# Turning and weighing the attention probabilities half a tick after their scores instead of a whole tick

## The chip, the cores and the metric
The kernel runs on one core of one Trainium2 chip. The metric is the device time of one execution in microseconds (us). A core has five engines that run their own instruction streams and meet by semaphores: TensorE (PE), VectorE (DVE), ScalarE (ACT), GpSimd (POOL) and SyncE (SP), which issues the DMAs here.

## The reference
Two layers of a hybrid decoder block on one sequence of 512 tokens, width 1024. Cut to what matters:

```
for l in range(2):
    h = rms_norm(x, norm1_g[l]) * (1 + sc1) + sh1
    z, xbc, dt, q, k, v, gate_s, gate_a = split(h @ w_in[l])
    y_ssm = mamba2_branch(z, xbc, dt, ...) @ w_ssm_out[l]
    y_att = diff_attention_branch(q, k, v, ...) @ w_attn_out[l]
    x = x + g1 * ((sigmoid(gate_s) * y_ssm + sigmoid(gate_a) * y_att) @ w_out[l])
    x = x + g2 * (square(relu(norm2(x) @ w_ff1[l])) @ w_ff2[l])
```

The attention has 8 heads. Each head has two sets of scores over 64 channels, with rotary embedding on q and k; a causal softmax is taken of each, and the weights are `pr[0] - lam * pr[1]`. These multiply the values (128 wide), and the head's output is normalised (`rms_norm(o, subln_g)`). Everything is float32.

## The kernel before
Every large product is made in three TensorE passes on a high and a low part (`w_hi`, `w_lo`, `h_hi`, `h_lo`): lines 553 to 555, or 576 to 578 where tokens are on the partitions. Weights come in units of 256 columns. ACT makes `w_hi` of half a unit (`convert`, line 903), POOL makes `w_lo` of it (`low`, line 1750), and PE multiplies half a unit in four *parts* (`fill(at, 4)`).

The attention is laid out in 32 *ticks*. Tick n belongs to block n: head n // 4 and query block j = n % 4, which looks at j + 1 blocks of 128 keys, so operations get longer with j. A block goes through these steps:

- `scores(n)`, PE line 804: two products into PSUM banks 0 and 1, after both are free again.
- `maxima(n)`, DVE lines 1592 to 1597: mask and row maxima.
- `expo(n)`, ACT line 1118: two exponentials into `probs`; they free banks 0 and 1.
- `difference(n)`, DVE lines 1604 to 1611: divides by the sums and subtracts.
- `turn_probs(n)`, PE line 618: transposes into bank 2. `probs_out(n)`, ACT line 1125, copies it out to `probsT`.
- `weigh(n)`, PE line 815: times the values, into bank 3.
- Once per head: `o_square` (ACT line 1132), `o_norm` (DVE lines 1617 and 1619, with a power on POOL, line 1738, between them), `turn_o` (PE), `o_out` (ACT line 1137), `o_low` (DVE line 1625, which frees bank 2).

PE has the projections of the same layer as its other work: the units q, k, v of the next heads and the gates, 2 ticks each, in the order q1 k1 v1 gs0 q2 k2 v2 gs1 q3 k3 v3 gs2 gs3 ga0 and so on. What these units leave in PSUM is taken out by `taken(tick)` on ACT, last in the tick: for a q or k unit four copies of 32 rows into `swap` (line 1061, `take_qk`), for a gate one or two tanh. DVE then does the rotary product (`rope`, lines 1520 to 1523; line 1520 frees the PSUM bank) or the gate (line 1632). q and k units are taken out in ticks 2 to 5, 10 to 13 and 18 to 21: two half units each, one in each of four ticks. I call these the rope ticks. Every engine runs its instructions in the order in which its program writes them, so this order and the semaphores set everything. The order inside tick n before the change is:

```
PE    scores(n+1)  turn_probs(n-1)  weigh(n-2)  [turn_o]  fill 4
ACT   probs_out(n-1)  [o_square]  convert  expo(n+1)  [o_out]  taken(n)
DVE   difference(n)  maxima(n+1)  [o_norm]  [o_low]  rope or gate
POOL  low  [power for o_norm]
```

`probs` has two buffers, by j % 2. Bank 2 is used by `turn_probs` and `turn_o` in turn; banks 0 and 1 hold one block's scores at a time.

Of the kernel before, what the change touches and what calls it, by code (L numbers as in the profile page):

```python
# [209 lines left out]
def build(nc, stream, dtw, params, consts, ropes, xT, xsave, out):  # L210
    ctx = ExitStack()
    with ctx:
# [308 lines left out]
        def pe_program(pe):  # L521
# [115 lines left out]
            for l in range(DEPTH):  # L637
# [55 lines left out]
                def fill(first, count):  # L693
                    for p in range(first, first + count):
                        mid_part(p)
                    return first + count
# [99 lines left out]
                def scores(n):  # L796
                    pair, h, j = ATT[n]
                    if h == 0 and j == 0:

                        pe.wait_ge(S_["rope"], mid_at(l, "rope", 4 * pair + 3) + (1 + ROPE_CREDIT))  # L800
                    for part in range(2):
                        rows = slice(part * AD, (part + 1) * AD)
                        b = take(l, (f"s{part}", n))
                        mm(b[:, 0:(j + 1) * P], qT[rows, pair % 2, h, j * P:(j + 1) * P],
                           kT[rows, pair % 2, h, 0:(j + 1) * P], start=True, stop=True).then_inc(aux_full[part], 1)
# [14 lines left out]
                def turn_probs(n):  # L820
                    j = ATT[n][2]
                    b = take(l, ("p", n))
                    pe.wait_ge(S_["p"], mid_at(l, "p", n) + 1)
                    transposes(b, lambda t: probs[:, j % 2, 0, t * P:(t + 1) * P], n=j + 1)\
                        .then_inc(aux_full[2], 1)
# [8 lines left out]
                for n in range(len(ATT)):  # L834
                    if n + 1 < len(ATT):
                        scores(n + 1)
                    if n:
                        turn_probs(n - 1)
                    if n > 1:
                        weigh(n - 2)  # L840
                    if n > TB and n % TB == 2:
                        turn_o(n // TB - 1)
                    at = fill(at, 4)
                turn_probs(len(ATT) - 1)
                weigh(len(ATT) - 2)
                at = fill(at, 4)
                weigh(len(ATT) - 1)
                at = fill(at, 4)
                turn_o(AH - 1)
                st = Step(l, "mix")  # L850

# [42 lines left out]
        def act_program(act):  # L894
# [55 lines left out]
            for l in range(DEPTH):  # L950
# [203 lines left out]
                for n in range(len(ATT)):  # L1154
                    if n == 0:
                        take_v(U_Q + 2, 0)
                    if n:
                        probs_out(n - 1)
                    if n > TB and n % TB == 1:
                        o_square(n // TB - 1)  # L1160
                    for half in HALVES_AT[T_ATT + n]:
                        convert(l, half // 2, half % 2)
                    if n + 1 < len(ATT):
                        expo(n + 1)
                    if n > TB and n % TB == 2:
                        o_out(n // TB - 1)
                    taken(T_ATT + n)
                probs_out(len(ATT) - 1)
                for half in HALVES_AT[T_END]:
                    convert(l, half // 2, half % 2)  # L1170
                o_square(AH - 1)
# [51 lines left out]
        def dve_program(dve):  # L1223
# [120 lines left out]
            for l in range(DEPTH):  # L1344
# [291 lines left out]
                for n in range(len(ATT)):  # L1636
                    difference(n)
                    if n + 1 < len(ATT):
                        maxima(n + 1)
                    if n > TB and n % TB == 1:  # L1640
                        o_norm(n // TB - 1)
                    if n > TB and n % TB == 2:
                        o_low(n // TB - 1)
                    for j in range(2):
                        for m in since(T_ATT + n, U_AT, U_AO, 1 + j):
                            kind, k = AT_UNITS[m - U_AT]
                            if kind in ("q", "k"):
                                rope(m, 2 * k + (kind == "k"), j)
                            elif kind == "gs":
                                gate_ssm(k, j)  # L1650
# [83 lines left out]
        def pool_program(pool):  # L1734
            gp = nc.gpsimd

            def power(src, dst):
                return gp.tensor_tensor(dst[:], src[:], half[:], ALU.pow)

            def rsqrt_of_x(step):  # L1740
                pool.wait_ge(S_["ms"], step("ms") + 1)
                power(ms, rs).then_inc(S_["rs"], 1)

            def low(l, n, half):

                slot = n % 2
                pool.wait_ge(hi_ready, lo_at(l, n, half))
                for q in range(2 * half, 2 * half + 2):
                    ks = slice(2 * q, 2 * q + 2)
                    gp.tensor_tensor(w_lo[:, slot, ks], raw[:, slot, ks], w_hi[:, slot, ks].bitcast(F32),  # L1750
                                     ALU.subtract)
                pool.drain().then_inc(lo_ready, 1)  # L1752

            def low_unit(l, n):
                low(l, n, 0)
                low(l, n, 1)

            pool.wait_ge(ready, 1)
            for l in range(DEPTH):
                st = Step(l, "start")  # L1760
                if l:
                    low_unit(l, 0)
                rsqrt_of_x(st)
                if l == 0:
                    low_unit(l, 0)
                low_unit(l, 1)

                def heads(ap):
                    return ap.rearrange("p (h n) -> p h n", h=HG)

                def by_head(ap, c, t):
                    return ap[:, t, c:c + HG].unsqueeze(2).broadcast_to([P, HG, HD])

                def group(g):

                    if g == 0:
                        pool.wait_ge(S_["dt_a"], l * TOTAL["dt_a"] + 2)
                    for n in (3 * g + 1, 3 * g + 2):
                        for j in range(2):
                            key = ("x", n, j)  # L1780
                            pool.wait_ge(aux_free[BANK_OF[key][0]], full_at(l, key) + AUX_CREDIT)
                    if g:

                        pool.wait_ge(S_["m_used"], mid_at(l, "m_used", HG * g))
                    yv = y_tok[:, g]

                    for t in range(TB):
                        gp.tensor_tensor(heads(xdt[:, t]), heads(yv[:, t, :]), by_head(tok, g * HG, t), ALU.mult)
                    pool.drain().then_inc(S_["xdt"], 1)

                    for t in range(TB - 1):
                        gp.tensor_tensor(heads(xd[:, t]), heads(xdt[:, t]), by_head(tok, 2 * HEADS + g * HG, t), ALU.mult)
                    pool.drain().then_inc(S_["xd"], 1)

                    skip = par[:, C_DSK + g * HG:C_DSK + (g + 1) * HG].unsqueeze(2).broadcast_to([P, HG, HD])
                    for t in range(TB):
                        gp.tensor_tensor(heads(yv[:, t, :]), heads(yv[:, t, :]), skip, ALU.mult)
                    pool.drain().then_inc(S_["dx"], 1)

                for tick in range(T_FIRST, T_ATT):  # L1800
                    if 0 <= tick < T_POST and tick % HG == 0:
                        group(tick // HG)
                    for part in HALVES_AT[tick]:
                        low(l, part // 2, part % 2)
                    for g in range(GROUPS):
                        if tick + 1 == Y_TICK[g]:
                            pool.wait_ge(S_["y_ms"], mid_at(l, "y_ms", g) + 1)
                            power(y_ms, y_rs).then_inc(S_["y_rs"], 1)

                def rsqrt_of_o(head):  # L1810
                    pool.wait_ge(S_["o_ms"], mid_at(l, "o_ms", head) + 1)
                    power(y_ms, y_rs).then_inc(S_["o_rs"], 1)

                for n in range(len(ATT)):
                    for part in HALVES_AT[T_ATT + n]:
                        low(l, part // 2, part % 2)
                    if n > TB and n % TB == 1:
                        rsqrt_of_o(n // TB - 1)
                for part in HALVES_AT[T_END]:
                    low(l, part // 2, part % 2)  # L1820
                rsqrt_of_o(AH - 1)
                st = Step(l, "mix")
                for n in range(U_AO + 1, U_FF + 2):
                    low_unit(l, n)
                rsqrt_of_x(st)
                for n in range(U_FF + 2, UNITS):
                    low_unit(l, n)
            rsqrt_of_x(Step(DEPTH, "start"))
# [113 lines left out]
```

## Time and profile before
| | |
|---|---|
| median of 3 runs | 2545.16 us (2544.76 to 2545.73) |
| the profiled execution | 2544.76 us, its span 2543.0 us |
| PE busy | 2385.1 us, 94% of the span |
| DVE, ACT, POOL busy | 1399.3, 1004.8, 1088.3 us |
| attention of layer 0, first scores to last `turn_o` | 532.45 to 830.47 us |
| attention of layer 1, first scores | 1771.66 us |

The span is what the profiler saw from first to last instruction; 1.76 us of the execution lie around it. PE's busy time counts matmuls at whatever clock was granted, and a wait of PE is not in it. The mean granted clock of the whole span is 0.97 of full speed.

### The profile page before, as it was taken

How to read it: one execution, taken by the hardware profiler on the slowest of the kernel's cores; microseconds unless marked ns; L12 is line 12 of the kernel's file. 1: busy time of each engine (PE TensorE's matmuls, PEld its weight loads, DVE VectorE, ACT ScalarE, POOL GpSimd, SP SyncE). 2: the span in 40 equal slices, each digit the busy share in tenths (PEclk: the TensorE clock that was granted, in tenths of full speed). 3: DMA queues.
4: the chain of work that ended last, by engine and by line, in shares of the span. 5: the costliest groups of instructions: out<-in, count | busy, mean ns of one | idle time of the engine just before them, and what ended most of it. 6: DMA issues, size and time to landing. Idle time of an engine off the chain costs nothing.

```text
span 2543.0 us, 32150 instructions
## 1 busy us (share of the span) xinstructions
PE 2385.1 (94%) x11866; PEld 1958.4 (77%) x11866; DVE 1399.3 (55%) x2047; ACT 1004.8 (40%) x1864; POOL 1088.3 (43%) x825
## 2 busy tenths in 40 slices
PE   7899998998889989999988999999988899899997
PEld 6677897876667868888866778988777678688886
DVE  6766665545554548777867675622555524422323
ACT  3354553254444332322333555533444432322331
POOL 1355544433223534544434644554232344444542
PEclk9999999999989989999999999999899999899998
DMA  6211123621112435455422121232111132232221
GB/s 231 81 61 50 59 90 118 198 75 58 59 51 75 152 113 195 174 178 194 164 93 67 56 69 51 75 101 90 59 59 59 59 116 91 75 100 93 98 100 50
DMA packets 84812, 250.27 MB, mean 98 GB/s; under 512 B 7472, under 2 KB 34480, under 8 KB 79280
## 3 DMA queue, kind: packets, MB, share of 16 engines
q1 hardware_dynamic: 84656, 248.22, 28.7%
q8 instruction: 94, 1.54, 0.3%
q14 instruction: 62, 0.51, 0.1%
HBM read 244.00 MB, written 4.19 MB: 98 GB/s over the span
## 4 chain that ended last, share of the span: by engine, by line
PE 33%; issue 30%; POOL 12%; POOLq 11%; DVE 7%; ACT 3%; DVEq 2%; DMA 1%; ACTq 1%; SPq 0%
POOL w_lo L1750 11%; POOLq L1752 11%; PE gemm L553 5%; PE gemm L555 5%; PE gemm L554 5%; PE aux L714 3%; PE gemm L576 3%; PE gemm L577 2%; PE gemm L578 2%; ACT swap L1061 1%; PE aux L618 1%; PE aux L701 1%; PE aux L725 1%; PE aux L730 1%; ACT probs L1118 1%
## 5 line engine op out<-in xcount | busy, mean ns | idle before, releaser
L1750 POOL TENSOR_TENSOR w_lo<-raw,w_hi 128x512 fp32r<-128x512 f32 x704 | 962.9, 1388 | 1346.9 <-ACT w_hi L903 1339.7
L903 ACT ACTIVATE w_hi<-raw 128x1024 fp32r<-128x1024 f32 x352 | 371.0, 1057 | 692.0 <-PE gemm L555 621.0
L553 PE MATMUL gemm<-h_hi,w_hi 128*128 128x512 f32 x1504 | 609.6, 405 | 25.1 <-DVE conv L1414 19.7
L554 PE MATMUL gemm<-h_lo,w_hi 128*128 128x512 f32 x1504 | 593.4, 395 | 0.0
L555 PE MATMUL gemm<-h_hi,w_lo 128*128 128x512 f32 x1504 | 593.1, 394 | 0.0
L553 PEld LDWEIGHTS gemm<-h_hi,w_hi 128*128 128x128 f32 x1504 | 288.4, 192 | 86.9 <-issue 30.4
L555 PEld LDWEIGHTS gemm<-h_hi,w_lo 128*128 128x128 f32 x1504 | 287.2, 191 | 62.7
L554 PEld LDWEIGHTS gemm<-h_lo,w_hi 128*128 128x128 f32 x1504 | 288.3, 192 | 58.8 <-issue 1.9
L553 PE MATMUL gemm<-op_hi,w_hi 128*128 128x512 f32 x608 | 238.5, 392 | 0.2
L555 PE MATMUL gemm<-op_hi,w_lo 128*128 128x512 f32 x608 | 236.8, 389 | 0.0
L554 PE MATMUL gemm<-op_lo,w_hi 128*128 128x512 f32 x608 | 236.6, 389 | 0.0
L576 PE MATMUL gemm<-w_hi,h_hi 128*128 128x256 f32 x768 | 226.9, 295 | 3.6 <-ACT zh L1035 2.2
L577 PE MATMUL gemm<-w_hi,h_lo 128*128 128x256 f32 x768 | 219.1, 285 | 0.0
L578 PE MATMUL gemm<-w_lo,h_hi 128*128 128x256 f32 x768 | 219.0, 285 | 0.0
L1294 DVE SCALAR_TENSOR_TENSOR late_acc<-ada_late,first,late_acc 128x256 f32<-128x256 f32 x210 | 156.9, 747 | 7.5
L576 PEld LDWEIGHTS gemm<-w_hi,h_hi 128*128 128x128 f32 x768 | 149.5, 195 | 7.2 <-issue 6.7
L577 PEld LDWEIGHTS gemm<-w_hi,h_lo 128*128 128x128 f32 x768 | 149.4, 195 | 2.5 <-issue 2.4
L1002 ACT ACTIVATE seg<-aux,tok 128x128 f32<-128x128 f32 x256 | 73.3, 369 | 195.1 <-PE aux L714 184.3
L578 PEld LDWEIGHTS gemm<-w_lo,h_hi 128*128 128x128 f32 x768 | 149.1, 194 | 0.0
L1698 DVE TENSOR_TENSOR usq<-relu 128x512 f32<-128x512 f32 x64 | 66.1, 1033 | 144.8 <-ACTq L1219 141.8
L1718 DVE SCALAR_TENSOR_TENSOR x<-gemm,ada,x 128x512 f32<-128x512 f32 x64 | 45.8, 747 | 162.2 <-PE gemm L555 154.3
L1118 ACT ACTIVATE probs<-aux,smalls 128x128 f32<-128x128 f32 (+3 forms) x128 | 66.1, 521 | 172.2 <-DVEq L1598 171.9
(195 smaller groups left out, 3527.4 us busy)
## 6 DMA issues: line engine op xcount, KB each, us to landing
raw<-stream SPq DMA_DIRECT2D x336, 512.0 KB
ada_late<-stream SPq DMA_DIRECT2D x30, 1024.0 KB, 4.8
ada_early<-stream SPq DMA_DIRECT2D x40, 256.0 KB, 4.2
raw<-stream SPq DMA_DIRECT2D x32, 256.0 KB
ada_pe<-stream SPq DMA_DIRECT2D x4, 1024.0 KB, 16.4
ada_first<-stream SPq DMA_DIRECT2D x4, 1024.0 KB, 18.4
x<-xT SPq DMA_DIRECT2D x2, 2048.0 KB, 10.9
xsave<-x SPq DMA_DIRECT2D x1, 2048.0 KB, 7.5
```

What stands on the lines that cost most here:

```text
L553: mm(o, w_hi[:, slot, k, cols], hi[:, k, :], start=k == 0, stop=False)
L554: mm(o, w_hi[:, slot, k, cols], lo[:, k, :], start=False, stop=False)
L555: last = mm(o, w_lo[:, slot, k, cols], hi[:, k, :], start=False, stop=k == KB - 1)
L576: mm(o, h_hi[:, k, toks], w_hi[:, slot, k, :], start=k == 0 and t % 2 == 0, stop=False, skip_group_check=True)
L577: mm(o, h_lo[:, k, toks], w_hi[:, slot, k, :], start=False, stop=False, skip_group_check=True)
L578: last = mm(o, h_hi[:, k, toks], w_lo[:, slot, k, :], start=False, stop=k == KB - 1, skip_group_check=True)
L714: last = mm(b[:, t * P + (r % 2) * HD:t * P + (r % 2 + 1) * HD], seg[:, r % 2, t, :], xdt[:, t, r % HG * HD:(r % HG + 1) * HD], start=True ...
L903: A(w_hi[:, slot, ks], raw[:, slot, ks], ACT.Copy).then_inc(hi_ready, 1)
L1118: A(probs[:, j % 2, part, 0:(j + 1) * P], ab[part][:, 0:(j + 1) * P], ACT.Exp, scale=AD ** -0.5, bias=mxn[:, col:col + 1], accum_out=den[: ...
L1294: STT(acc[:, n % 2], where[:, k], cact[:, k:k + 1], acc[:, n % 2], ALU.mult, ALU.add)\
L1750: gp.tensor_tensor(w_lo[:, slot, ks], raw[:, slot, ks], w_hi[:, slot, ks].bitcast(F32), ALU.subtract)
L1752: pool.drain().then_inc(lo_ready, 1)
```

## The change
Block n is turned in the middle of its own tick and weighed in the middle of the next; before, it was turned at the start of tick n+1 and weighed at the start of tick n+2. `fill` is split in two halves round this, so PE does two parts of projection, then the turn, then two parts. The end of a head (`o_square`, `o_norm`, the power, `turn_o`, `o_out`, `o_low`) moves a tick earlier with it. On ACT, `probs_out` and `o_square` leave the head of the tick, ahead of `convert` and `expo`, and come behind `expo`, ahead of `taken`. No instruction is added or removed.

```diff
                     if n + 1 < len(ATT):
                         scores(n + 1)
+                    at = fill(at, 2)
+                    turn_probs(n)
                     if n:
-                        turn_probs(n - 1)
-                    if n > 1:
-                        weigh(n - 2)
-                    if n > TB and n % TB == 2:
+                        weigh(n - 1)
+                    if n > TB and n % TB == 1:
                         turn_o(n // TB - 1)
-                    at = fill(at, 4)
-                turn_probs(len(ATT) - 1)
-                weigh(len(ATT) - 2)
-                at = fill(at, 4)
+                    at = fill(at, 2)
+                at = fill(at, 3)
                 weigh(len(ATT) - 1)
-                at = fill(at, 4)
+                at = fill(at, 5)
                 turn_o(AH - 1)
...
                     if n == 0:
                         take_v(U_Q + 2, 0)
-                    if n:
-                        probs_out(n - 1)
-                    if n > TB and n % TB == 1:
-                        o_square(n // TB - 1)
                     for half in HALVES_AT[T_ATT + n]:
                         convert(l, half // 2, half % 2)
                     if n + 1 < len(ATT):
                         expo(n + 1)
-                    if n > TB and n % TB == 2:
+                    probs_out(n)
+                    if n and n % TB == 0:
+                        o_square(n // TB - 1)
+                    if n > TB and n % TB == 1:
                         o_out(n // TB - 1)
                     taken(T_ATT + n)
-                probs_out(len(ATT) - 1)
...
                     difference(n)
                     if n + 1 < len(ATT):
                         maxima(n + 1)
+                    if n and n % TB == 0:
+                        o_norm(n // TB - 1)
                     if n > TB and n % TB == 1:
-                        o_norm(n // TB - 1)
-                    if n > TB and n % TB == 2:
                         o_low(n // TB - 1)
...
-                    if n > TB and n % TB == 1:
+                    if n and n % TB == 0:
                         rsqrt_of_o(n // TB - 1)
```

The first piece is PE's, then ACT's, DVE's and POOL's.

ACT in ticks 3 to 5 of a layer, before: `swap` is the copy of a q or k unit (`take_qk`), `w_hi` is `convert`, `probs,smalls` is `expo`, `probsT` is `probs_out`, `o_n` is `o_square`, `op_hi` is `o_out`.

```order
L1061 ACTIVATE swap<-gemm 32x512 x4
L1125 ACTIVATE probsT<-aux 128x512
L903 ACTIVATE w_hi<-raw 128x1024
L1118 ACTIVATE probs,smalls<-aux,smalls 128x256 x2
L1061 ACTIVATE swap<-gemm 32x512 x4
L1125 ACTIVATE probsT<-aux 128x128
L1132 ACTIVATE o_n,smalls<-aux 128x128 x4
L903 ACTIVATE w_hi<-raw 128x1024
L1118 ACTIVATE probs,smalls<-aux,smalls 128x384 x2
L1061 ACTIVATE swap<-gemm 32x512 x4
```

The same place of the changed kernel, from the `swap` of tick 3 to that of tick 5 (its lines are numbered 2 lower):

```order
L1059 ACTIVATE swap<-gemm 32x512 x4
L901 ACTIVATE w_hi<-raw 128x1024
L1116 ACTIVATE probs,smalls<-aux,smalls 128x256 x2
L1123 ACTIVATE probsT<-aux 128x128
L1130 ACTIVATE o_n,smalls<-aux 128x128 x4
L1059 ACTIVATE swap<-gemm 32x512 x4
L901 ACTIVATE w_hi<-raw 128x1024
L1116 ACTIVATE probs,smalls<-aux,smalls 128x384 x2
L1123 ACTIVATE probsT<-aux 128x256
L1135 ACTIVATE op_hi<-aux,odd 128x512
L1059 ACTIVATE swap<-gemm 32x512 x4
```

`probsT`, `o_n` and `op_hi` now stand between the exponentials and the `swap` that follows; before, nothing stood there in these ticks.

PE at the start of tick 7, before: `kT,qT` is `scores(8)`, `con,probs` is `turn_probs(6)`, `v_tok` is `weigh(5)`.

```order
L554 MATMUL gemm<-h_lo,w_hi 128x512
L555 MATMUL gemm<-h_hi,w_lo 128x512
L804 MATMUL aux<-kT,qT 128x128 x2
L618 MATMUL aux<-con,probs 128x128 x3
L815 MATMUL aux<-v_tok,probsT 128x128 x2
L553 MATMUL gemm<-h_hi,w_hi 128x512
L554 MATMUL gemm<-h_lo,w_hi 128x512
```

The middle of tick 7 in the changed kernel, twelve projection matmuls behind `scores(8)`: now `turn_probs(7)` and `weigh(6)`.

```order
L554 MATMUL gemm<-h_lo,w_hi 128x512
L555 MATMUL gemm<-h_hi,w_lo 128x512
L618 MATMUL aux<-con,probs 128x128 x4
L815 MATMUL aux<-v_tok,probsT 128x128 x3
L553 MATMUL gemm<-h_hi,w_hi 128x512
L554 MATMUL gemm<-h_lo,w_hi 128x512
```

The turn of block 7 has moved from the start of tick 8 to the middle of tick 7, and only the scores still stand at a tick's start.

## Rows read from the trace of the kernel before
**Rows 1.** The page: busy time by engine.
```profile
PE 2385.1 (94%) x11866; PEld 1958.4 (77%) x11866; DVE 1399.3 (55%) x2047; ACT 1004.8 (40%) x1864; POOL 1088.3 (43%) x825
```
**Rows 2.** Waits of PE, whole span: total us, times, longest.
```profile
PE aux L804 <- ACT probs L1118: 38.2, 20, 3.0
...
PE aux L618 <- DVE op_lo L1625: 13.1, 14, 1.1
```
**Rows 3.** Windows, ticks 7, 9, 11, 12, 14, 15, 23: length, engines, PEclk, DMA.
```profile
596.40:604.50 8.10, 7.00 (x37) 5.55 (x36) 4.82 (x14) 4.07 (x10) 2.54 (x2) 1.00 0.04 8
...
611.86:619.33 7.47, 7.47 (x38) 5.68 (x38) 1.95 (x7) 3.60 (x14) 2.76 (x3) 1.00 0.18 63
...
627.36:637.77 10.41, 6.98 (x37) 5.46 (x36) 7.12 (x13) 4.82 (x10) 2.66 (x2) 0.99 0.24 85
637.77:648.70 10.93, 10.93 (x62) 10.06 (x63) 6.03 (x12) 5.48 (x13) 2.54 (x2) 0.70 0.15 48
...
658.38:670.07 11.69, 8.41 (x36) 5.91 (x37) 7.67 (x13) 5.23 (x11) 3.37 (x3) 1.00 0.26 83
670.07:679.98 9.91, 8.69 (x36) 6.90 (x36) 5.16 (x14) 4.54 (x11) 2.54 (x2) 0.83 0.13 44
...
745.61:756.92 11.31, 10.09 (x35) 7.88 (x35) 5.14 (x14) 4.54 (x11) 2.51 (x2) 0.70 0.14 46
```
**Rows 4.** Timeline of ACT, POOL, DVE in rope tick 11: start, us, instruction [idle before].
```profile
627.06 0.69 ACT L1137 ACTIVATE op_hi<-aux,odd 128x512 fp32r<-128x512 f32 x1
627.77 2.39 ACT L1061 ACTIVATE swap<-gemm 32x512 f32<-32x512 f32 x4
630.19 0.49 ACT L1125 ACTIVATE probsT<-aux 128x384 f32<-128x384 f32 x1
630.85 1.06 ACT L903 ACTIVATE w_hi<-raw 128x1024 fp32r<-128x1024 f32 x1 [0.17 <-issue]
631.99 2.66 POOL L1750 TENSOR_TENSOR w_lo<-raw,w_hi 128x512 fp32r<-128x512 f32 x2 [6.58 <-ACT w_hi L903]
633.35 1.59 DVE L1609 TENSOR_SCALAR probs<-probs,smalls 128x512 f32<-128x512 f32 x1
635.02 0.75 DVE L1611 SCALAR_TENSOR_TENSOR probs<-probs,smalls 128x512 f32<-128x512 f32 x1
...
638.23 1.79 ACT L1061 ACTIVATE swap<-gemm 32x512 f32<-32x512 f32 x3 [0.17 <-issue]
```
**Rows 5.** Timeline of DVE, tick 15: the product of line 1609 alone.
```profile
672.64 0.48 DVE L1609 TENSOR_SCALAR probs<-probs,smalls 128x512 f32<-128x512 f32 x1
```
**Rows 6.** Timeline of ACT, rope tick 13: the first of four `o_square`, and what follows them.
```profile
651.63 0.28 ACT L1132 ACTIVATE o_n<-aux 128x128 f32<-128x128 f32 x1 [0.39 <-issue]
...
652.93 1.06 ACT L903 ACTIVATE w_hi<-raw 128x1024 fp32r<-128x1024 f32 x1 [0.16 <-issue]
```
**Rows 7.** Timeline of DVE and POOL, ticks 8 and 9.
```profile
609.39 1.42 DVE L1632 SCALAR_TENSOR_TENSOR mix<-g_tanh,mix 128x512 f32<-128x512 f32 x1 [2.59 <-ACTq L1080]
619.10 1.01 POOL L1738 TENSOR_TENSOR smalls<-smalls 128x4 f32<-128x4 f32 x1 [0.18 <-issue]
620.14 0.69 DVE L1619 TENSOR_TENSOR o_n<-aux,smalls 128x512 f32<-128x512 f32 x1 [4.81 <-POOL smalls L1738]
```
**Rows 8.** Timeline of DVE and PE, end of tick 14.
```profile
666.24 0.62 DVE L1611 SCALAR_TENSOR_TENSOR probs<-probs,smalls 128x384 f32<-128x384 f32 x1
670.07 1.06 PE L804 MATMUL aux<-kT,qT 64*128 64x128 f32 x4 [2.03 <-ACT probs L1118]
```
**Rows 9.** Timeline of PE, tick 31 of layer 0, and the first projection matmuls behind its turn.
```profile
811.22 0.55 PE L618 MATMUL aux<-con,probs 128*128 128x128 f32 x3 [0.84 <-DVE op_lo L1625]
...
811.97 0.48 PE L553 MATMUL gemm<-h_hi,w_hi 128*128 128x512 f32 x1
812.28 0.40 PE L554 MATMUL gemm<-h_lo,w_hi 128*128 128x512 f32 x1
812.52 0.40 PE L555 MATMUL gemm<-h_hi,w_lo 128*128 128x512 f32 x1
```

## The prediction, made before the changed kernel was run
> **What bounds the kernel now.** I read the page's busy times first: PE is busy for 94% of the span [rows 1], so a change of order can bring only what PE waits for or loses to a low clock. Second, PE's waits: the largest is of `scores` for the exponentials that free banks 0 and 1, 38.2 us in 20 places; the turn waits 13.1 us for `o_low` to free bank 2 [rows 2]. All lie in the attention. Third, the ticks one by one. Tick n is counted from the start of `scores(n+1)`, t(n). Tick 9 takes 7.47 us with PE busy throughout; that is PE's own work. The rope ticks 11 and 12 take 10.41 and 10.93, tick 14 takes 11.69 and tick 15 9.91 [rows 3]. In tick 12 PE has no wait left, but its granted clock averages 0.70, a mix of its levels 1.2 and 2.4 GHz: its idle time turned into slow work. So in ticks 11 to 14 something slower than PE sets the pace.
>
> Fourth, the timeline of tick 11 shows what. One `swap` begins at 627.77, the next at 638.23: a loop of 10.46 us [rows 4]. ACT copies q or k (2.39); DVE does the rope, then `difference`, whose line 1609 takes 1.59 us beside POOL's `w_lo` and ends when that ends (POOL 631.99 + 2.66 = 634.65), where alone it takes 0.48 [rows 4, 5]; line 1611 ends at 635.77, then come `maxima`, then `expo`, then the next `swap`. PE is not in this loop, and `probs_out` and `o_square` are in it only as far as they delay `convert` and with it `w_lo`. That is the key to the forecast.
>
> On SBUF a rule bears on this. The Trainium skill, page "SBUF — State Buffer", section "Who interferes with whom", says that a DVE instruction with two SBUF inputs, or in a two-port mode, and a GpSimd instruction exclude each other for the whole instruction. By that rule an earlier `w_lo` moves the blocked time forward on to the rope's last sum and does not remove it; the 1.59 against 0.48 us agree with the rule [rows 4, 5].
>
> **The change part by part.** Three rope groups per layer (ticks 2 to 5, 10 to 13, 18 to 21), two layers. I write d(n) for the end of `difference(n)`. All terms are in us on PE's end time, positive is slower.
>
> (a) `probs_out` now stands between `expo(n+1)` and `swap(n)`, inside the loop. It takes 0.49 us for j = 2 [rows 4]; from that row I scale 0.28, 0.38, 0.49, 0.60 for j = 0 to 3, 1.75 in all, with 0.17 us of issue each (the 0.17 before `w_hi`): 2.4 per group. In exchange `convert` comes right behind the `swap` and `w_lo` starts some 0.66 us earlier (630.85 - 630.19). Where line 1609 waits for `w_lo` (I see that in five of eight rope ticks followed) this gives part back; but the first POOL piece then falls on the rope's last sum, and line 1609 runs its own 0.48 after the second, where before it ran under it. I credit 0.2 in three or four ticks: 1.7 remains. Bounds 0 (it all comes back) and 2.4.
>
> (b) `o_square` of ticks 4, 12, 20 likewise. Four squares from 651.63 to 652.93 with what follows: 1.3 [rows 6]. Before, this ran beside DVE's rope and `difference`; the cover is gone: +1.3, bounds 0 and 1.3. DVE's `o_norm` waits for it and for the power (1.01 + 0.69, rows 7), about 2.3 behind the squares, and hides beside the swap's 2.39.
>
> (c) `o_out` (0.69 + 0.1, rows 4) enters the loop in ticks 5, 13 and 21. In groups 2 and 3 another one leaves at ticks 10 and 18 (627.06, just ahead of the swap, rows 4); group 1 had none. +0.8 in group 1, 0 in the others.
>
> (d) The way into groups 2 and 3. Before, in tick 9 DVE waits 4.81 us for the power, which is queued behind `w_lo`, and `expo(11)` ends just ahead of `o_out` at 627.06, about 22.45 after t(8) = 604.50 [rows 3, 4, 7]. After, the same chain runs in tick 8 but starts late: PE does scores (0.6), two parts (12 matmuls at 0.24, rows 9: 2.9), turn (0.3), weigh (1.1), ending near t(8)+4.95; squares to 6.25; mean and power to 7.6; `o_n` 0.69 and drain to 8.5; the two gates 1.42 to 9.9, and the second meets `w_lo(9)`, 10.4; `difference(9)` starts under the same `w_lo` and ends at 12.7. The middle of tick 9 on PE is 7.6 + 0.9 + 2.9 = 11.4, so PE waits 1.3. Carried on: t(10) = 12.7 + 1.3 + 2.9 = 16.9 against 619.33 - 604.50 = 14.83 [rows 3]; `maxima(10)`, `expo(10)`, `probs_out`, `o_out` and `o_low` to 18.1; `difference(10)` under `w_lo(10)` to 21.3; `maxima(11)` and `expo(11)` to 25.1. That is 2.65 later than before. +2.65 for groups 2 and 3, bounds 0 (POOL misses DVE and the gates come earlier) and 4.
>
> (e) The way out. Before, t(15) = 670.07 comes 3.2 after d(14) = 666.86 [rows 8], by way of `maxima` and `expo`. After, PE waits for d(14) in mid-tick and then has turn and weigh (1.0) and two parts (2.9) to do: 3.9. +0.7 per group; no bound far from it.
>
> (f) Waits that go. The turn's wait for `o_low` disappears where PE is not held by the loop: 1.1 at ticks 7, 15, 23 (the longest of rows 2) and 0.8 at ticks 27 and 31 [rows 9]: -4.9 per layer. In the rope ticks the same wait, and that of `scores` for `expo`, go too but bring nothing, since PE then waits for d(n) at the turn instead.
>
> (g) Clock. Ticks 15 and 23 take 9.91 and 11.31 us at a granted 0.83 and 0.70 [rows 3] where tick 7, of the same content, took 8.10: 1.8 and 3.2 lost to half speed. After, by my replay PE's longest waits (about 4 us) lie in the middle of ticks 11 and 13, and the slow stretch behind each fills the waits that follow; the way out is at full speed. -5.0 per layer; the other end is 0 (another slow stretch falls there), or +3 if one falls on group 1 too.
>
> (h) New waits for the turn outside the loop: at ticks 25 and 27, where two gates and `o_norm` stand in one tick or `w_lo` meets them, 1.3 (as tick 9 in (d)) and 1.7: +3.0 per layer, bounds 0 and 4.
>
> (i) Each tick now has two islands of short matmuls. The first projection matmul behind one is followed after 0.31 us, the next after 0.24 [rows 9]: 0.1 in some 14 ticks that PE bounds, +1.4 per layer, bounds 0 and 2.5.
>
> Sum per layer: group 1 1.7 + 1.3 + 0.8 + 0.7 = 4.5; groups 2 and 3 (1.7 + 1.3 + 2.65 + 0.7) x 2 = 12.7; (f) -4.9; (g) -5.0; (h) +3.0; (i) +1.4: **+11.7 us**. Two layers: +23.4. Against the profiled execution of 2544.76 us this is 2568.2; the median of the runs is 0.4 higher, so I say **2568.5 us**. DMA, POOL's total and the end of the layer keep their work: the last turns have five parts of projection behind them where they had four.
>
> **The rivals.**
> *Faster.* The loop does not grow, because what ACT does after `expo` it no longer does before `w_lo`, and line 1609 ends with `w_lo` ([rows 4] speaks for it: 0.66 earlier in each such tick), and (d), (h) and (i) are at their lower ends. Then per layer +0.8 + 2.1 (c, e) - 4.9 - 5.0 = -7.0, in all -14: 2531. Against it: (b) and (c) have no give-back, and line 1611 must run after POOL either way. It decides at the point where `swap` to `swap` stays under 10.5 in the four rope ticks.
> *No change.* (a) and (d) half as large, (h) and (i) nothing, the rest as forecast: per layer 0.85 x 3 + 1.3 x 3 + 0.8 + 2.1 + 1.3 x 2 - 9.9 = +2.1, in all 2549. For it: both terms rest on which DVE instruction POOL happens to meet.
> *Slower still by the clock.* All of (a) to (e), but each group ends in a slow stretch as ticks 15 and 23 do now; (g) is 0 and (h), (i) are at the top: per layer 11.7 + 5.0 + 1.0 + 1.1 = 18.8, in all 2582; with (a) and (d) at the top too, 2592. For it: PE idles more per tick than before, and the clock was low behind waits of 2 to 3 us already [rows 3]. Against it: waits that follow a slow stretch absorb it.
>
> **How the numbers follow.** Forecast with its neighbourhood (2556 to 2578) 0.50, slower still 0.20, no change 0.15, faster 0.15. 0.2% is about what a measurement of this kernel can tell from no change: 5 us. The range reaches from below the no-change case almost to the top of the slow one, 2543 to 2588; what is left out is most of the faster case and a little of the slow one. Some of the no-change case falls above those 5 us, so faster 0.14, same 0.12, slower 0.74.
>
> **What would show it.** Right if PE's waits of `scores` for `probs` vanish and new waits of the turn for `difference` of 2 to 4 us stand in ticks 3 to 6, 11 to 14, 19 to 22; if `swap` to `swap` is 11 to 12.5 us there; if `probsT` and the squares stand between `expo` and `swap`; if the wait for `op_lo` is gone. (d) is right if PE waits about 1.3 us at the turn of tick 9. Wrong if the ticks of the rope groups stay at 10.5 or the attention of a layer gets shorter than its 298 us; (g) is wrong if the tick behind a group has a clock below 1.

## The result and the profile after

| | before | after |
|---|---|---|
| median of 4 runs each | 2545.44 us | **2591.88 us** (2589.17 to 2594.97) |
| ratio, 95% interval | | **1.0177** (1.0163 to 1.0193) |
| profiled execution, its span | 2544.76, 2543.0 us | 2592.25, 2590.5 us |
| attention of layer 0, first scores to last `turn_o` | 298.0 us | 325.7 us |
| attention of layer 1 | 302.3 us | 323.3 us |

The change costs 46.4 us by the medians, where the prediction had 23.4 and a range that ended at 2588. All of it lies in the attention: 27.7 + 21.0 = 48.7 us there, 47.5 in the span. The page of the changed kernel, busy time by engine, answers to [rows 1]:

```profile
PE 2391.4 (92%) x11866; PEld 1960.3 (76%) x11866; DVE 1417.7 (55%) x2047; ACT 1007.8 (39%) x1864; POOL 1090.6 (42%) x825
```

PE is busy 6.3 us longer, at a mean granted clock of 0.962 instead of 0.970, and not busy 41.2 us longer (199.1 against 157.9 us of the span). Where it is not busy, its waits say: total us, times, longest.

```profile
PE aux L618 <- DVEq L1609: 56.6, 28, 4.2
PE aux L618 <- ACT probsT L1123: 40.1, 14, 3.0
...
PE aux L804 <- ACT probs L1116: 3.8, 2, 1.9
```

DVEq L1609 is the drain behind `difference`. The waits of [rows 2] went as forecast: `scores` for `probs` from 38.2 us to 3.8, that for `op_lo` altogether. The first row is the forecast wait in the middle of the tick. The second is one that the prediction does not have at all: 14 waits of 2.4 to 3.0 us, one in each of ticks 5, 9, 13, 17, 21, 25 and 29 of both layers. PE line 618 is the helper for both `turn_probs` and `turn_o`, so the row alone does not say which of them waits. The windows say where: ticks 8, 9, 13 and 15 (length, then the engines, PEclk, DMA).

```profile
613.87:621.24 7.37, 7.37 (x39) 5.69 (x38) 2.07 (x7) 4.69 (x16) 3.54 (x3) 1.00 0.39 129
621.24:635.21 13.97, 10.10 (x38) 7.25 (x37) 8.59 (x17) 3.37 (x8) 2.55 (x2) 0.76 0.12 38
663.68:680.30 16.62, 9.82 (x61) 8.68 (x61) 8.63 (x17) 8.34 (x17) 3.96 (x3) 0.79 0.10 33
688.88:696.12 7.24, 7.24 (x39) 5.79 (x38) 4.54 (x13) 4.05 (x9) 2.52 (x2) 1.00 0.09 25
```

Tick 9, bound by PE alone at 7.47 us before [rows 3], takes 13.97: about 3.9 us of waits and 2.6 us more busy time for the same projection products at clock 0.76. Tick 15 on the other hand fell from 9.91 us at clock 0.83 to 7.24 at 1.00. The timeline of tick 9 (start, us, instruction, idle before and what ended it):

```profile
621.90 0.69 DVE L1628 SCALAR_TENSOR_TENSOR mix<-g_tanh,mix 128x512 f32<-128x512 f32 x1
...
622.55 2.55 POOL L1746 TENSOR_TENSOR w_lo<-raw,w_hi 128x512 fp32r<-128x512 f32 x2 [1.51 <-ACT w_hi L901]
622.75 1.11 DVE L1604 TENSOR_TENSOR smalls<-smalls,odd 128x1 f32<-128x1 f32 x1
623.78 1.47 DVE L1605 TENSOR_SCALAR probs<-probs,smalls 128x256 f32<-128x256 f32 x1
...
625.99 0.41 PE L618 MATMUL aux<-con,probs 128*128 128x128 f32 x2 [0.87 <-DVEq L1609]
626.23 0.39 PE L815 MATMUL aux<-v_tok,probsT 128*128 128x128 f32 x2
...
627.84 0.58 ACT L1116 ACTIVATE probs<-aux,smalls 128x384 f32<-128x384 f32 x1 [5.37 <-DVEq L1594]
628.41 0.57 ACT L1116 ACTIVATE probs<-aux,smalls 128x384 f32<-128x384 f32 x1
629.18 0.38 ACT L1123 ACTIVATE probsT<-aux 128x256 f32<-128x256 f32 x1
629.62 1.12 PE L618 MATMUL aux<-con,o_n 128*128 128x128 f32 x4 [3.00 <-ACT probsT L1123]
630.77 0.69 ACT L1135 ACTIVATE op_hi<-aux,odd 128x512 fp32r<-128x512 f32 x1 [1.21 <-PE aux L618]
```

This is the missing wait. `turn_probs(9)` writes bank 2 at 625.99; `turn_o` writes the same bank and must wait until `probs_out(9)` has copied it. On ACT that copy is behind `expo(10)`, and `expo(10)` waits for `maxima(10)`, which on DVE begins only when `difference(9)` is done. PE asks for the bank at 626.62 and gets it at 629.62. Before, `probs_out` stood at the head of ACT's tick. `turn_o` waited for it there too, but in 5 of 14 places only (ticks 6, 14 and 22) and for 1.3 us at most. This row of the kernel before is one that the prediction did not take up:

```profile
PE aux L618 <- ACT probsT L1125: 6.2, 5, 1.3
```

I call this theory **W**: what the change costs is the wait of `turn_o` for `probs_out`, with the slow clock behind it.

In a rope tick the same wait also lengthens the loop. Tick 13:

```profile
667.64 2.95 POOL L1746 TENSOR_TENSOR w_lo<-raw,w_hi 128x512 fp32r<-128x512 f32 x2 [2.40 <-ACT w_hi L901]
667.89 1.59 DVE L1519 TENSOR_TENSOR kT<-qc,swap 128x512 f32<-128x512 f32 x1
...
671.61 0.41 PE L618 MATMUL aux<-con,probs 128*128 128x128 f32 x2 [3.95 <-DVEq L1609]
...
674.81 0.39 ACT L1123 ACTIVATE probsT<-aux 128x256 f32<-128x256 f32 x1
675.25 1.12 PE L618 MATMUL aux<-con,o_n 128*128 128x128 f32 x4 [2.85 <-ACT probsT L1123]
676.40 0.69 ACT L1135 ACTIVATE op_hi<-aux,odd 128x512 fp32r<-128x512 f32 x1 [1.21 <-PE aux L618]
677.11 2.39 ACT L1059 ACTIVATE swap<-gemm 32x512 f32<-32x512 f32 x4
```

`swap` stands behind `o_out`, which waits for `turn_o`: ACT idles 1.21 us between `probsT` and `op_hi`, and the `swap` begins that much later.

### The profile page after: what moved, and what is told of

Same layout as the page of the kernel before. It is cut to its first block, busy times and chain, and to the rows that moved or that the text cites. A ratio compares the mean times of both kernels' runs of the same rounds, so it can differ in the third digit from the quotient of the medians.

```text
span 2590.5 us, 32150 instructions
## 1 busy us (share of the span) xinstructions
PE 2391.4 (92%) x11866; PEld 1960.3 (76%) x11866; DVE 1417.7 (55%) x2047; ACT 1007.8 (39%) x1864; POOL 1090.6 (42%) x825
## 4 chain that ended last, share of the span: by engine, by line
PE 42%; issue 21%; POOL 9%; DVE 9%; POOLq 8%; ACT 5%; DVEq 3%; DMA 1%; ACTq 1%; SPq 0%
POOL w_lo L1746 9%; POOLq L1748 8%; PE gemm L553 8%; PE gemm L555 8%; PE gemm L554 8%; PE aux L714 3%; PE gemm L576 2%; PE gemm L577 2%; PE gemm L578 2%; PE aux L618 2%; ACT swap L1059 2%; ACT probs L1116 1%; PE aux L701 1%; DVE smalls L1604 1%; PE aux L725 1%
## 5 line engine op out<-in xcount | busy, mean ns | idle before, releaser
L553 PE MATMUL gemm<-h_hi,w_hi 128*128 128x512 f32 x1504 | 619.2, 412 | 25.1 <-DVE conv L1410 19.7
L576 PEld LDWEIGHTS gemm<-w_hi,h_hi 128*128 128x128 f32 x768 | 151.6, 197 | 12.1 <-issue 12.0
## 6 DMA issues: line engine op xcount, KB each, us to landing
x<-xT SPq DMA_DIRECT2D x2, 2048.0 KB, 10.9
```

The lines of the kernel that those rows point to most:

```text
L553: mm(o, w_hi[:, slot, k, cols], hi[:, k, :], start=k == 0, stop=False)
L576: mm(o, h_hi[:, k, toks], w_hi[:, slot, k, :], start=k == 0 and t % 2 == 0, stop=False, skip_group_check=True)
```

## The experiments

Theories: W; its rival **L**, that the longer rope loop (terms (a) to (e)) is larger than forecast and the new wait only fills time that PE would lose anyway. No kernel here leaves an instruction out; only order changes. Each ratio is against the kernel before in the same round of runs, whose median lay between 2543.2 and 2547.5 us.

**1. `turn_o` two parts later** (x1). Two parts of projection stand between the turn and `turn_o`:

```diff
-                    if n > TB and n % TB == 1:
-                        turn_o(n // TB - 1)
                     at = fill(at, 2)
+                    if n > TB and n % TB == 1:
+                        turn_o(n // TB - 1)
```

`o_out` goes behind `taken`, `o_low` behind rope and gate.

> The changed kernel, with turn_o two parts of projection later (at the end of its tick), o_out behind taken and o_low behind the rope or gate; all else as changed. Theory W (the cost I left out): in the changed kernel turn_o stands right behind turn_probs in the one bank 2, so it waits for probs_out, which stands behind expo on ACT: 40.1 us in 14 waits, with slow clock behind them, about 22 us per layer in ticks 9, 17, 25 and 29. Then this kernel loses those waits and takes 2546 to 2556. Theory L (the loss is the growth of the loop swap-rope-difference-maxima-expo in the rope ticks): only o_out leaves the loop, about 1 us in each of six groups, 2583 to 2588.

Measured 2566.15 us, ratio 1.0082 (1.0065 to 1.0100): 25.7 us less than after, and 21.1 above before (2545.05 us in this round). Waits of PE:

```profile
PE aux L618 <- DVEq L1609: 83.6, 40, 5.2
...
PE aux L618 <- ACT probsT L1123: 1.5, 6, 0.3
```

The wait is gone and tick 9 is 9.0 us long, but the forecast wait for `difference` grew from 56.6 to 83.6 us: some of W's time was in parallel with it. Both expectations missed. W holds about 26 of the 46 us at most, since the edit also takes `o_out` out of the loop, for which L had some 6 us. The 21 left are near the 23 of the prediction, which knew no W; that is no confirmation of its terms, as the next run leaves 14.

**2. `probs_out(n)` ahead of `expo(n+1)`** (x6), on ACT alone:

```diff
-                    if n + 1 < len(ATT):
-                        expo(n + 1)
                     probs_out(n)
+                    if n + 1 < len(ATT):
+                        expo(n + 1)
```

> The changed kernel, with only ACT's order changed: probs_out(n) ahead of expo(n+1) instead of behind it; PE, DVE and POOL as changed. Theory W: the copy no longer waits for maxima, turn_o waits under 1 us instead of 3, and in the rope ticks probs_out leaves the loop beside maxima (some 2 us per group): 2530 to 2545. Theory T (turning a block in the middle of its own tick is itself too early, whatever ACT does): the waits of the turn for difference, 56.6 us in 28, stay and the time stays above 2575.

Measured 2559.24 us, ratio 1.0050 (1.0034 to 1.0067), 32.6 less than after. PE in tick 9:

```profile
620.74 0.41 PE L618 MATMUL aux<-con,probs 128*128 128x128 f32 x2 [1.52 <-DVEq L1609]
620.98 0.39 PE L815 MATMUL aux<-v_tok,probsT 128*128 128x128 f32 x2
621.62 0.66 PE L618 MATMUL aux<-con,o_n 128*128 128x128 f32 x4 [0.25 <-ACT probsT L1123]
```

3.00 became 0.25, by moving the copy alone. Both expectations missed here too (2530 to 2545, or above 2575): the kernel stays 14 us above before, and the wait for `difference` grew to 72.3 us. The edit takes more away than W: `probs_out` also leaves the rope loop, which is term (a), forecast at 10 us in all. So x1 and x6 bound what W costs when the loop is there, 26 and 33 us with something else in each; neither is W alone.

**3. `o_square` in the loop, in the kernel before** (x2): only that step of the change, ahead of `taken`.

```diff
-                    if n > TB and n % TB == 1:
-                        o_square(n // TB - 1)
                     for half in HALVES_AT[T_ATT + n]:
                         convert(l, half // 2, half % 2)
                     if n + 1 < len(ATT):
                         expo(n + 1)
+                    if n > TB and n % TB == 1:
+                        o_square(n // TB - 1)
```

> The kernel before, with only o_square moved behind expo(n+1), ahead of taken(n), in ticks n % 4 == 1. It prices my term (b) alone. Theory L: 1.3 us enter the loop in ticks 5, 13 and 21 of each layer, so +8 us (2550 to 2556), with swap to swap in those ticks 11.7 instead of 10.5. Rival: ACT has slack there, and in the other ticks expo comes 1.3 us earlier: 2540 to 2546.

Measured 2541.16 us, ratio 0.9985 (0.9975 to 0.9995). The interval from `swap` to `swap` with the squares in it grew by some 2 us (10.3 to 12.3), as (b) says and more, but tick 11 shrank from 10.4 to 8.8 us: `convert` of tick 9 no longer stands behind the squares, `w_lo` is through before the power is due, DVE waits 1.12 us for the power instead of 4.81 [rows 7], and the group starts earlier. The rival (2540 to 2546) held. Term (b) is right as a piece of the loop and wrong as a price of the kernel in the old order. The 0.15% gain is small enough that I build nothing on its sign; the execution in the trace is also the slowest of its ten, 2547.78 us.

**4. `swap` first, in the kernel before** (x3). ACT's `taken(n)` goes ahead of `convert` and `expo(n+1)`, which takes `expo` out of the way of the `swap`:

```diff
+                    taken(T_ATT + n)
                     for half in HALVES_AT[T_ATT + n]:
                         convert(l, half // 2, half % 2)
...
-                    taken(T_ATT + n)
```

> The kernel before, with taken(n) on ACT ahead of convert and expo(n+1) instead of behind them. If the loop swap - rope - difference - maxima - expo sets the pace of the rope ticks, the 2.4 us copy now runs beside difference and maxima and leaves it: the loop falls from 10.5 to about 8 us, near PE's own 7.5, and with the waits of scores for expo the slow clock goes: 2470 to 2500. Rival: PE is held by expo for another reason (POOL's blocking of difference): 2530 to 2545.

Measured 2509.69 us, ratio 0.9858 (0.9839 to 0.9878). The loop was what bounds the rope ticks: most fall to 7 to 9 us, and the rival (2530 to 2545) is out. The forecast of 2470 to 2500 was missed by 10 us, because ticks 6, 14 and 22 stay at 12.1. POOL and DVE in tick 5 show why:

```profile
576.85 2.50 POOL L1750 TENSOR_TENSOR w_lo<-raw,w_hi 128x512 fp32r<-128x512 f32 x2 [5.98 <-ACT w_hi L903]
579.52 1.01 POOL L1738 TENSOR_TENSOR smalls<-smalls 128x4 f32<-128x4 f32 x1 [0.18 <-issue]
...
580.57 0.69 DVE L1619 TENSOR_TENSOR o_n<-aux,smalls 128x512 f32<-128x512 f32 x1 [6.61 <-POOL smalls L1738]
```

DVE, with the rope and the next `difference` behind it, idles 6.61 us for a power of 1.01 that is queued behind `w_lo`. The 4.81 of [rows 7] is the same wait.

**5. The power ahead of `w_lo`** (x10 in the kernel before; x9 with the `swap` first too), on POOL alone:

```diff
+                    if n > TB and n % TB == 1:
+                        rsqrt_of_o(n // TB - 1)
                     for part in HALVES_AT[T_ATT + n]:
                         low(l, part // 2, part % 2)
-                    if n > TB and n % TB == 1:
-                        rsqrt_of_o(n // TB - 1)
```

> The kernel before, with only the power ahead of w_lo on POOL. In tick 9 DVE waited 4.8 us for it and came into the rope group late. Theory: the way into groups 2 and 3 gets shorter, as with the squares moved: 2535 to 2542. Rival: the loop of the rope ticks sets the end anyway and slack is not worth anything: 2543 to 2547.

> The kernel before, with taken(n) ahead of convert and expo(n+1), and on POOL the power of o_norm ahead of w_lo in its tick. In the kernel with the swap alone moved, DVE waits 6.6 us in tick 5 for the power behind w_lo, and the rope and difference behind it are late: tick 6 takes 12.1 us instead of 8. If this wait sets ticks 6, 14 and 22, they fall by 3 to 4 us and the slow clock behind them goes: 2475 to 2490. Rival: w_lo comes later by the power and blocks DVE elsewhere: 2505 to 2512.

Measured: x10 2519.88 us, ratio 0.9892 (0.9877 to 0.9907); x9 **2461.21 us, ratio 0.9659 (0.9642 to 0.9675)**, faster than both kernels and than either edit alone: 86 us of gain, against 35 and 28 for the parts, each of which leaves the other as the next bound. Both forecasts were too cautious: 2535 to 2542 for x10 and 2475 to 2490 for x9. DVE's wait in tick 5 of x9, and two of its windows, ticks 9 and 14:

```profile
578.41 0.69 DVE L1619 TENSOR_TENSOR o_n<-aux,smalls 128x512 f32<-128x512 f32 x1 [1.12 <-POOL smalls L1738]
...
604.10:611.50 7.40, 7.40 (x38) 5.64 (x37) 5.02 (x12) 3.60 (x14) 3.89 (x3) 1.00 0.21 71
...
642.60:651.10 8.50, 8.25 (x37) 5.88 (x36) 5.67 (x10) 5.08 (x11) 5.00 (x4) 1.00 0.20 62
```

No tick from 2 to 29 is over 8.5 us. This is a whole-tick order, the one the change gave up.

**6. `swap` first in the changed kernel, without and with W** (x4, x7). x4 makes the edit of x3 in the changed kernel; x7 makes that of x6 as well.

> The changed kernel, with taken(n) on ACT ahead of convert and expo(n+1); probs_out still behind expo. This takes the swap out of the loop of the rope ticks, as the same edit did in the kernel before (2545 to 2510). Theory W + L: the loop's growth no longer matters, but turn_o still waits 2.5 to 3 us for probs_out, once per head, now in all seven places of a layer with its slow clock: 2545 to 2560. Rival (the whole loss lies in the rope ticks' loop): it falls to the level of the kernel before with the same edit, 2510 to 2520.

> As the last kernel, and probs_out(n) ahead of expo(n+1) too. Theory W: some 25 to 30 us under the last one, as the same edit took 33 us from the changed kernel: 2518 to 2530, since what is left is the turn in the middle of its own tick, which waits for difference where gates, o_norm and w_lo stand ahead of it. Theory T- (the half-tick turn costs nothing once ACT's order is right): 2505 to 2512, equal to the kernel before with its swap first.

Measured x4 2537.63 us, ratio 0.9963 (0.9948 to 0.9977); x7 2498.08 us, ratio 0.9806 (0.9792 to 0.9821). All four forecasts were missed: x4 was to take 2545 to 2560, or 2510 to 2520, and x7 2518 to 2530 by W, or 2505 to 2512 by T-. x4 has the row `ACT probsT L1123: 40.1, 14, 3.0` word for word as the changed kernel has, x7 3.2 us in all. With the `swap` out of the loop, the copy ahead of `expo` is worth 39.5 us. That this is nearly the 40.1 of the row is chance: between the two profiled executions (41.9 us apart) PE's idle time fell by 25.1 us, 36.9 less for `probsT` and 10.7 more for `difference`, and its busy time by 16.8, which is clock. That more comes of it here than in x1 (26) and x6 (33) fits a loop that hid part of W there.

x7 is also 0.5% faster than x3, the whole-tick order with the `swap` first (0.9806 against 0.9858). So a half tick is not dearer in every order.

**7. What is left in the half-tick order** (x11, x12, x13, x14). x11 is x7 with `convert` behind `expo`; x12 is x11 with the power ahead of `w_lo`; x13 is x7 with the power ahead of `w_lo`, the twin of x9; x14 is x13 with `turn_o` two parts later, as in x1.

> The changed kernel with taken(n) and probs_out(n) ahead of expo(n+1), as in the run at 2498, and convert(n) moved behind expo(n+1). In that run the turn still waits for difference 29.6 us in 17 places, 1.5 us in each tick 9, where w_lo of the same tick blocks difference. Theory P: convert at the head of the tick puts w_lo on difference, and later it falls on idle time of DVE: the waits at ticks 9, 17, 25 and 29 go, 2475 to 2488. Theory H (a half tick is simply too short for scores, maxima, exponentials, gates and difference): the waits stay, 2494 to 2502.

> The last kernel (the changed one with taken and probs_out ahead of expo, convert behind it: 2511 us), and on POOL the power of o_norm ahead of w_lo in ticks n % 4 == 0. In that kernel w_lo, now later, stood in front of the power, o_norm waited 2.4 us for it and the turn of ticks 9, 17, 25, 29 waited 1.9 us for difference. Theory P (w_lo's place is what makes a half tick too short): the waits at these ticks shrink to under 0.7 us, 2480 to 2492. Theory H (with o_square, o_norm and the gate ahead of difference a half tick is too short wherever w_lo stands): 1.0 us of wait and more stay in each, 2496 to 2508.

> The half-tick order with the swap at the head of ACT's tick, probs_out ahead of expo (as x7_swap_and_probs_first, 2498.1 us), and now the power of o_norm ahead of the tick's w_lo on POOL; convert stays where x7 has it. It is the half-tick twin of x9_before_swap_power_first (2461.2 us). In the run of swap-and-probs-first ticks 5, 13 and 21 of layer 0 take 12.3, 12.6 and 10.8 us and ticks 9, 17, 25 and 29 take 9.0 to 9.5, where the others take 7.2 to 7.6. Theory P (what is left is the power behind w_lo): the first three fall to 7.5 to 9 and the others to 8.5 or less, 2462 to 2476. Theory H (turning block n in its own tick leaves difference(n) too little time, power or no power): at least half of that time stays, 2480 to 2495, and the turn keeps waiting for difference, 20 us or more.

> As x13_swap_probs_power_first, and turn_o two parts of projection later, o_out and o_low behind it. Theory W (turn_o waits for probs_out) has nothing left to gain here, since probs_out stands ahead of expo: within 5 us of x13. A rival, that o_norm's result comes too late for turn_o in mid-tick: 5 to 15 us faster than x13.

| | us | ratio (95%) | wait of the turn for `difference`, us, times |
|---|---|---|---|
| x11 | 2511.17 | 0.9871 (0.9855 to 0.9888) | 36.9, 20 |
| x12 | 2503.00 | 0.9841 (0.9824 to 0.9857) | 31.1, 22 |
| x13 | 2501.82 | 0.9838 (0.9822 to 0.9854) | 30.1, 14 |
| x14 | 2488.68 | 0.9786 (0.9771 to 0.9800) | 30.1, 14 |

P fell in both its forms: x12 lies in H's range, x13 above both of its ranges, with the wait that H had named. In x11 both guesses missed, since a later `w_lo` only came to stand before the power. The power first, worth about 49 us between x3 and x9, brings nothing between x7 and x13 (0.9806 and 0.9838): about 30 us of waits stay. In x14 tick 5, and the end of tick 4:

```profile
572.80 0.17 DVE L1613 TENSOR_SCALAR smalls<-smalls 128x4 f32<-128x4 f32 x1 [4.34 <-ACTq L1131]
574.02 2.53 POOL L1746 TENSOR_TENSOR w_lo<-raw,w_hi 128x512 fp32r<-128x512 f32 x2
574.09 0.69 DVE L1615 TENSOR_TENSOR o_n<-aux,smalls 128x512 f32<-128x512 f32 x1 [1.12 <-POOL smalls L1734]
...
575.53 1.58 DVE L1517 TENSOR_TENSOR swap<-swap,rope_sin 128x512 f32<-128x512 f32 x1
...
577.19 1.60 DVE L1519 TENSOR_TENSOR kT<-qc,swap 128x512 f32<-128x512 f32 x1
...
580.94 0.41 PE L618 MATMUL aux<-con,probs 128*128 128x128 f32 x2 [3.22 <-DVEq L1609]
...
588.27 0.16 DVE L1604 TENSOR_TENSOR smalls<-smalls,odd 128x1 f32<-128x1 f32 x1
```

`o_n` waits only 1.12 us for the power, but DVE has idled 4.34 us ahead of it, for the squares, which follow `weigh(3)`, and that now stands in the middle of tick 4. Behind `o_n` come the rope and `difference(5)`, both beside `w_lo`, and all of it has to be through half a tick after `scores(6)`. In the whole-tick order it has the whole tick. That is theory H, and the waits narrow it: all 14 that x14 has left for `difference` stand in ticks 5, 9, 13, 17, 21, 25 and 29 of the two layers, each right behind a tick with `o_norm`. In the other ticks of the rope groups and behind them (3, 4, 6, 10 to 12, 14, 18 to 20, 22) the turn does not wait for `difference`, and they take 7.2 to 7.6 us. So half a tick is long enough in most ticks; it was too short in those where `o_norm` stands ahead of the rope or gate and of `difference` on DVE. Whether `o_norm` placed behind the rope or gate, or left a tick later as before, would bring the half-tick order level, no run shows.

The best half-tick order run (x14) stands 1.3% behind x9 (0.9786 against 0.9659), whose twin in the half-tick order is x13. x14's own rival held as well: 13 us for a later `turn_o`. PE's busy and idle time in the profiled executions, us:

| | before | after | x1 | x6 | x3 | x4 | x7 | x13 | x14 | x9 |
|---|---|---|---|---|---|---|---|---|---|---|
| busy | 2385.1 | 2391.4 | 2376.1 | 2377.0 | 2370.7 | 2376.5 | 2359.7 | 2367.9 | 2358.8 | 2356.0 |
| idle | 157.9 | 199.1 | 187.0 | 176.5 | 133.7 | 160.0 | 134.9 | 133.3 | 131.6 | 104.8 |

Of the 10.8 us between the profiled executions of x13 and x14, 9.1 are busy time for the same instructions, that is clock, and 1.7 waits. Between x14 and x9 it is the other way round: 26.8 of 29.6 us are idle time, near the 30.1 of waits for `difference` that x9 does not have.

## Why the prediction was wrong, step by step

- **The reading of the bound** held. The loop from `swap` to `swap` sets the rope ticks, not PE (x3: 35 us).
- **(a), (b), (c)**, the loop. `swap` to `swap` was forecast at 11 to 12.5 us. Measured in layer 0: 11.0, 12.2, 13.0; 10.9, 11.8, 13.0; 11.3, 12.4, 13.0. The third of each group is over the range, and has in it the 1.2 us that `o_out` waits for `turn_o` (W). The waits for `difference` were forecast at 2 to 4 us in every rope tick; measured in layer 0 they are 3.1 to 4.2 in ticks 3, 5, 11, 13, 19, 21 and 0.75 to 1.2 in ticks 4, 6, 12, 14, 20, 22. As prices on the end time they were not tested one by one, except (b): forecast +1.3 a group, 8 us in all, x2 measured -4 in the old order.
- **(d) is the step that failed**: it let `turn_o` follow without a wait, and so put at nothing the wait of `turn_o` for bank 2, that is for `probs_out` behind `expo` on ACT. The runs show 14 such waits, 40.1 us, worth 26 to 40 us. (d) was right up to the turn of tick 9: forecast t(8) + 12.7 with a wait of 1.3, measured 625.99 - 613.87 = 12.1 with 0.87. It then goes on as "t(10) = 12.7 + 1.3 + 2.9", where the 1.3 are turn, weigh and `turn_o` without any wait. Measured: t(10) at 635.21 - 613.87 = 21.3 instead of 16.9, by 3.00 of waiting and the slow clock behind it. Carried to the end of `expo(11)` the term is 640.59 - 613.87 = 26.7 against 22.45 before: +4.3, where +2.65 was forecast and 4 was the upper bound. The same wait is missing in ticks 5, 13 and 21, inside the groups, and in ticks 25 and 29, which no term covers. The order put on record had `turn_o` behind the turn on PE and `probsT` behind the exponentials on ACT, both writing or reading bank 2; the prediction did not follow the bank from one to the other.
- **(e)** held: d(14) is 684.44 + 0.62 = 685.06 (line 1607) and t(15) 688.88, 3.8 us, where 3.9 was forecast and 3.2 stood before.
- **(f), (g)** held. Ticks 7, 15 and 23 took 8.10, 9.91 and 11.31 us [rows 3] and now 7.2 each at clock 1.00: -7.6 where -8.3 was forecast. What (g) did not have is slow clock behind W in ticks 9, 17, 25 and 29.
- **(h)** missed twice: no PE wait for W in ticks 25 and 29, and a wait in tick 27 that is not there (7.2 us). The forecast rested on [rows 7], 609.39 1.42, read as two gate products. It is one (the row ends in x1), beside `w_lo`; alone it takes 0.69 (621.90 above). Tick 25 has 0.87 for `difference`, and 3.00 for W. Ticks 9, 17, 25 and 29 of layer 0 together are 22 us longer, of which the prediction had 2.6 + 1.3.
- **(i)** nothing: tick 8 takes 7.37 us, where it took 7.4.

By stretch of layer 0, forecast and measured: ticks 0 and 1, nothing and +2.1, the way in, which no term had; 2 to 7, +3.4 and +6.7; 8 to 15, +3.4 and +6.8; 16 to 23, +2.0 and +5.4; from 24 to the last `turn_o`, +2.8 and +6.7. Each of the last four misses by 3 to 4 us, and each has one or two ticks with a `turn_o`.

The rival "slower still by the clock" ended at 2592, close to the time measured, by luck: it has slow stretches behind the groups, where the clock was 1.00. It would have sent a reader to the wrong place. The first two rivals are out.

How W's price splits between waiting and slow clock follows from the table: from after to x1 PE's idle time falls by 12.1 us and its busy time by 15.3, from x4 to x7 by 25.1 and 16.8. What stays open is W's price by itself, since each run that takes it away moves something else, and why the clock falls behind one such wait and not behind another. That x14 and x9 differ by theory H rests on the waits that remain, not on a kernel that takes H alone away.

## What to carry to other kernels

When an order on one engine is changed, list for each buffer, PSUM banks above all, who writes it next and which instruction on another engine has to let it go, and look at what stands ahead of that instruction in its queue. A release that came first in the queue was free; behind an instruction that itself waits for a third engine it made 40 us of waits here, and moving it gave 26 to 40 us, more than the 23 of all the terms that were worked out to a tenth of a microsecond. The row of such a wait stood in the profile before, small, with 6.2 us. And the cheapest gain was in the profile before: a 1 us instruction queued behind a 2.5 us one, with the loop that bounds the tick waiting for it.

## What the runs showed of the hardware

A wait of 3 us can cost PE more than 3 us. PE in tick 13 of the changed kernel, behind its waits of 3.95 and 2.85 us: 256-column products

```profile
667.14 0.28 PE L576 MATMUL gemm<-w_hi,h_hi 128*128 128x256 f32 x1
667.26 0.28 PE L577 MATMUL gemm<-w_hi,h_lo 128*128 128x256 f32 x1
...
677.02 0.41 PE L577 MATMUL gemm<-w_hi,h_lo 128*128 128x256 f32 x1
677.23 0.41 PE L578 MATMUL gemm<-w_lo,h_hi 128*128 128x256 f32 x1
...
678.90 0.28 PE L577 MATMUL gemm<-w_hi,h_lo 128*128 128x256 f32 x1
679.02 0.28 PE L578 MATMUL gemm<-w_lo,h_hi 128*128 128x256 f32 x1
```

They start 0.12 us apart before the waits, 0.21 behind them and 0.12 again from 678.90. The granted clock of the stretch 675.30 to 678.90 is 0.51 of full speed: the lower of the two levels, 1.2 GHz. In tick 9 this was 2.6 us on top of 3.9 us of waits. The same waits need not bring it each time: tick 9 of layer 0 and of layer 1 in x13, where the instructions and their order are the same (windows; the turn of the first waits 1.43 us for `difference`):

```profile
609.65:620.77 11.12, 9.44 (x38) 6.69 (x37) 7.69 (x16) 3.37 (x7) 6.08 (x5) 0.85 0.28 94
...
1832.30:1841.80 9.50, 7.84 (x37) 5.51 (x36) 6.32 (x12) 3.37 (x7) 6.06 (x5) 1.00 0.35 111
```

The clock makes 1.6 us between them. In x14 tick 9 takes 9.1 and 9.0 us in the two layers, both at 1.00.

While POOL's `w_lo` runs, even DVE's smallest instruction is held: line 1604 on 128x1 took 1.11 us at 622.75 and 0.16 in x14 at 588.27. The Trainium skill, page "SBUF — State Buffer", section "Who interferes with whom", says that a DVE instruction with two SBUF inputs contends with a GpSimd instruction that reads SBUF. The trace agrees, and also with the shift that the prediction drew from it: in tick 13 the rope's last sum, line 1519, takes 1.59 us beside `w_lo` (667.64), where line 1609 took 1.59 before [rows 4].
